# Gates and branch products by token, the merged state turned on TensorE, and 23 unread products in the routing

## The edit

The gates' blocks and the branch chunks are made with `by_token`. The gated branches and their sum (`merged`) so have tokens on the partitions, and TensorE turns each of the four merged pieces into the layout that the output product needs: 8 transposes of 128x128 a piece, two pieces behind chunks 3 and 5 of the last branch block and two ahead of chunks 4 and 6 of the first output block. ScalarE and VectorE read the turned piece in PSUM instead of the merged one in SBUF. The output product's banks move from 0 to 3 to 4 to 7, those of the turned sum and the logits to 0 to 3. In the routing TensorE gets 20 products of 128 columns behind the logits' folding and 3 behind the ranks' products; their result is read by nobody.

```diff
--- before.py
+++ after.py
@@ -66,7 +66,7 @@
 MIX_FROM, GDN_AGAIN, ATT_FROM = 3, 10, 16
 CONV = ("q", "k", "v")
 TAPS = 5
-TOKEN_MAJOR = ("z", "av")
+TOKEN_MAJOR = ("z", "av", "ga", "gd")
 
 
 LEVELS = 6
@@ -442,7 +442,7 @@
         block_out = sem("block_out")
         gdn_sem = {e: sem(f"gdn_{e}") for e in ("dve", "act", "pool", "pe")}
         att_sem = {e: sem(f"att_{e}") for e in ("dve", "act", "pool", "pe")}
-        merge_dve, merge_pool = sem("merge_dve"), sem("merge_pool")
+        merge_dve, merge_pool, merged_turned = sem("merge_dve"), sem("merge_pool"), sem("merged_turned")
         x_again, out_dve = sem("x_again"), sem("out_dve")
         route_in, turned_read = sem("route_in"), sem("turned_read")
         route_pe, route_dve, route_act = sem("route_pe"), sem("route_dve"), sem("route_act")
@@ -900,6 +900,19 @@
                     att_stage(i, s)
 
 
+            def turn_merged(k):
+
+                pe.wait_ge(merge_pool, k + 1)
+                if k < 2:
+                    pe.wait_ge(merge_dve, 12)
+                else:
+                    pe.wait_ge(m_split_l, 2 * (k - 1))
+                for c in range(4):
+                    for t in range(TT):
+                        last = turn(bank(2 - 2 * (k % 2) + c // 2)[:, (c % 2) * T + t * P:(c % 2) * T + t * P + P],
+                                    gate(0, k)[:, 512 * t + c * P:512 * t + c * P + P], ident)
+                last.then_inc(merged_turned, 1)
+
             for k in range(4):
                 b0 = 4 * (k % 2)
                 if k == 0:
@@ -914,16 +927,18 @@
                     for c in range(HEADS):
                         if k == 0:
                             pe.wait_ge(y_split_l, 4 * br + c // 2 + 1)
-                        by_channel(M0 + (2 * k + br) * HEADS + c, b0 + 2 * br, [y[:, c, :] for y in y_part[br]],
-                                   c == 0, c == HEADS - 1)
+                        by_token(M0 + (2 * k + br) * HEADS + c, b0 + 2 * br, [y[:, c, :] for y in y_part[br]],
+                                 c == 0, c == HEADS - 1)
+                        if k == 3 and br and c in (3, 5):
+                            turn_merged((c - 3) // 2)
 
             def turn_sum(k):
 
                 pe.wait_ge(out_dve, 2 * (k + 1))
-                pe.wait_ge(turned_read, k) if k else pe.wait_ge(merge_dve, 16)
+                pe.wait_ge(turned_read, k) if k else pe.wait_ge(m_split_l, 8)
                 for c in range(4):
                     for t in range(TT):
-                        last = turn(bank(4 + c // 2)[:, (c % 2) * T + t * P:(c % 2) * T + t * P + P],
+                        last = turn(bank(c // 2)[:, (c % 2) * T + t * P:(c % 2) * T + t * P + P],
                                     x_sb[:, t, NB * k + c * P:NB * k + c * P + P], ident)
                 last.then_inc(route_pe, 1)
 
@@ -934,18 +949,21 @@
                 for c in range(4 * k, 4 * k + 4):
 
                     g = 64 * (c % 2)
-                    last = mm(bank(6)[g:g + NR, 0:T], w_route[:, c, :], h2T[:, c, :], start=(c < 2), stop=(c >= KC - 2))
+                    last = mm(bank(2)[g:g + NR, 0:T], w_route[:, c, :], h2T[:, c, :], start=(c < 2), stop=(c >= KC - 2))
                 last.then_inc(route_pe, 1)
 
 
-            pe.wait_ge(merge_dve, 12)
             for k in range(4):
-                if k >= 2:
+                if k < 2:
+                    pe.wait_ge(merge_dve, 14 + 2 * k)
+                else:
                     pe.wait_ge(out_dve, 2 * (k - 1))
                 for c in range(KC):
                     if k == 0:
                         pe.wait_ge(m_split_l, c // 2 + 1)
-                    by_token(O0 + KC * k + c, 2 * (k % 2), [h[:, c, :] for h in h_part], c == 0, c == KC - 1)
+                        if c in (4, 6):
+                            turn_merged(c // 2)
+                    by_token(O0 + KC * k + c, 4 + 2 * (k % 2), [h[:, c, :] for h in h_part], c == 0, c == KC - 1)
                     if k and c == 4:
                         turn_sum(k - 1)
                     if k and c == 10:
@@ -953,16 +971,23 @@
             turn_sum(3)
             route_logits(3)
 
+            def keep_busy(n):
+
+                for _ in range(n):
+                    mm(bank(5)[:, 0:P], ones, before, start=True, stop=True)
+
             pe.wait_ge(route_dve, LG_COPIED)
             for t in range(TT):
-                last = mm(bank(7)[:, NR * t:NR * t + NR], lg_T[:, t * P:(t + 1) * P], twice[:, 0:NR], start=True, stop=True)
+                last = mm(bank(3)[:, NR * t:NR * t + NR], lg_T[:, t * P:(t + 1) * P], twice[:, 0:NR], start=True, stop=True)
             last.then_inc(route_pe, 1)
+            keep_busy(20)
             pe.wait_ge(route_dve, MASK_READY)
             mm(bank(1)[:, 0:NE], before, m_mask[:, 0, :], start=True, stop=True)
             mm(bank(1)[:, NE:2 * NE], before, m_mask[:, 1, :], start=True, stop=False)
             mm(bank(1)[:, NE:2 * NE], ones, m_mask[:, 0, :], start=False, stop=True)
             mm(bank(1)[:, 2 * NE:3 * NE], ones, m_mask[:, 0, :], start=True, stop=False)
             mm(bank(1)[:, 2 * NE:3 * NE], ones, m_mask[:, 1, :], start=False, stop=True).then_inc(route_pe, 1)
+            keep_busy(3)
 
             def turn_picks(n):
 
@@ -1273,8 +1298,8 @@
             for k in range(8):
                 if k == 1:
                     feed(O0 + LEAD)
-                act.wait_ge(merge_pool, k // 2 + 1)
-                g = gate(0, k // 2)[:, 512 * (k % 2):512 * (k % 2) + 512].rearrange("p (a n) -> p a n", n=T)
+                act.wait_ge(merged_turned, k // 2 + 1)
+                g = bank(2 - 2 * (k // 2 % 2) + k % 2).rearrange("p (a n) -> p a n", n=T)
                 act_(h_part[0][:, 2 * k:2 * k + 2, :], g, ACT.Copy).then_inc(m_split_h, 1)
 
             rline = Line(act, route_act)
@@ -1689,12 +1714,12 @@
                 dve.wait_ge(chunk_used, O0 + KC * (k + 1))
                 for t in range(TT):
                     y = x_sb[:, t, NB * k:NB * k + NB]
-                    tt_(y, y, bank(2 * (k % 2) + t), ALU.add).then_inc(out_dve, 1)
+                    tt_(y, y, bank(4 + 2 * (k % 2) + t), ALU.add).then_inc(out_dve, 1)
                 if k < 3:
                     feed(O0 + KC * (k + 1) + 5 + LEAD)
 
                 dve.wait_ge(route_pe, 2 * k + 1)
-                tt_(h2T[:, 4 * k:4 * k + 4, :], banks[:, 4:6, :].rearrange("p b (c n) -> p (b c) n", c=2),
+                tt_(h2T[:, 4 * k:4 * k + 4, :], banks[:, 0:2, :].rearrange("p b (c n) -> p (b c) n", c=2),
                     spread(gffn_n[:, 4 * k:4 * k + 4], 4, T), ALU.mult).then_inc(turned_read, 1)
 
 
@@ -1704,12 +1729,12 @@
             rline(V.reciprocal(rstd, rstd))
             dve.wait_ge(route_pe, 8)
             for g in (0, 64):
-                rline(V.tensor_copy(lg_T[g:g + NR, :], bank(6)[g:g + NR, 0:T]))
+                rline(V.tensor_copy(lg_T[g:g + NR, :], bank(2)[g:g + NR, 0:T]))
             assert rline.n == LG_COPIED
 
             dve.wait_ge(route_pe, 9)
             for t in range(TT):
-                rline(stt_(logits[:, t], bank(7)[:, NR * t:NR * t + NR], rstd[:, t:t + 1], bias_r, ALU.mult, ALU.add))
+                rline(stt_(logits[:, t], bank(3)[:, NR * t:NR * t + NR], rstd[:, t:t + 1], bias_r, ALU.mult, ALU.add))
             glog = logits[:, :, 0:NG]
             BIG = 1024.0
 
```

## What the kernel has to compute

```python
p = h @ w_in                       # z, v of the attention, q, k, v, ..., gate_a, gate_d
y_a = gated delta rule of p        # (256, 1024)
y_d = differential attention of p  # (256, 1024)
merged = (jax.nn.sigmoid(gate_a) * (y_a @ w_branch_a)
          + jax.nn.sigmoid(gate_d) * (y_d @ w_branch_d))
x = x + merged @ w_out
# then RMSNorm, logits of 4 groups and 32 experts, top-1 group, top-2 experts in it,
# and the experts: silu(t @ w_gate) * (t @ w_up) @ w_down, weighted and added to x
```

## The kernel as it stood

| what | before |
|---|---|
| profiled execution | 1906.66 us, span 1904.8 us |
| PE busy | 1812.4 us (95%) |
| PE busy from 742 to 834 us (branches) | 91.24 us of 92, granted clock 1.00 |
| PE busy from 834 to 858 us (first output block) | 23.20 us of 24, 1.00 |
| PE busy from 931 to 946.2 us (routing) | 4.47 us of 15.2, granted clock 0.61 |
| PE matmuls of 256 columns, split products | 4224 (3 x 1408) |
| PE matmuls of 512 columns, split products | 768 (3 x 256) |
| PE idle in the experts' gate and up products, waiting for weights | 4.5 us and 2.2 us |
| DMA over most of the experts | 421 GB/s |

### One profiled run, no edit

The page is one execution under the profiler, slowest core; times in us unless marked ns, Lnnn a source line. Parts: engine busy times, 40 slices in busy tenths (PEclk is TensorE's granted clock), DMA queues, the critical chain, the costliest instruction groups (busy, mean ns, idle before and its releaser), DMA issues.

```text
span 1904.8 us, 31016 instructions
## 1 busy us (share of the span) xinstructions
PE 1812.4 (95%) x13305; PEld 1217.6 (64%) x13305; DVE 904.1 (47%) x1495; ACT 535.3 (28%) x876; POOL 77.7 (4%) x52
## 2 busy tenths in 40 slices
PE   7999999999999999999799999999999999999995
PEld 7978998987898999988643444433444434444331
DVE  6865567655546776675423333323323332323234
ACT  5653343533345665454400000000000000000001
POOL 0011020120200000110000000000000000000000
PEclk9999999999999999999899999999999999999997
DMA  6543333433233447757589999999999999999994
GB/s 237 189 143 112 112 112 112 134 112 132 96 129 119 147 146 254 253 204 265 211 352 421 420 421 420 422 422 421 421 421 420 421 421 421 420 421 420 421 421 190
DMA packets 128005, 539.94 MB, mean 283 GB/s; under 512 B 15601, under 2 KB 15867, under 8 KB 78075
## 3 DMA queue, kind: packets, MB, share of 16 engines
q1 hardware_dynamic: 127595, 537.92, 71.9%
q10 hardware_dynamic: 272, 0.01, 0.0%
HBM read 535.80 MB, written 2.10 MB: 282 GB/s over the span
## 4 chain that ended last, share of the span: by engine, by line
PE 44%; DMA 4%; DVE 2%; issue 0%; SPq 0%; ACT 0%; DVEq 0%; ACTq 0%
PE banks L1001 22%; PE banks L1025 10%; PE banks L987 6%; DMA arena<-in_w_exp_up_dram 4%; PE banks L1040 4%; DVE arena L1816 1%; PE banks L1010 1%; PE banks L973 0%; DVE arena L1873 0%; SPq L547 0%; DVE arena L1865 0%; DVE late L1807 0%; PE banks L958 0%; DVE arena L1707 0%; DVE late L1788 0%
## 5 line engine op out<-in xcount | busy, mean ns | idle before, releaser
L659 PE MATMUL banks<-rounded 128*128 128x256 f32 (+1 forms) x1664 | 513.6, 309 | 8.2 <-DVE rounded L1427 4.6
L660 PE MATMUL banks<-rounded 128*128 128x256 f32 (+1 forms) x1664 | 500.7, 301 | 0.0
L661 PE MATMUL banks<-rounded 128*128 128x256 f32 (+1 forms) x1664 | 500.2, 301 | 0.0
L1427 DVE TENSOR_TENSOR rounded<-arena,rounded 128x512 fp32r<-128x512 f32 x480 | 335.6, 720 | 218.6 <-ACT rounded L1141 216.0
L1141 ACT ACTIVATE rounded<-arena 128x512 fp32r<-128x512 f32 x480 | 296.6, 630 | 396.1 <-PE banks L661 394.0
L1001 PE MATMUL banks<-arena 128*64 128x512 f32 x1400 | 367.3, 597 | 4.5 <-DMA arena<-in_w_exp_up_dram 3.4
L659 PEld LDWEIGHTS banks<-rounded 128*128 128x128 f32 x1664 | 320.0, 192 | 30.0 <-issue 10.0
L661 PEld LDWEIGHTS banks<-rounded 128*128 128x128 f32 x1664 | 320.2, 192 | 10.5
L660 PEld LDWEIGHTS banks<-rounded 128*128 128x128 f32 x1664 | 320.3, 192 | 9.2
L1816 DVE SCALAR_TENSOR_TENSOR arena<-banks,arena 128x512 f32<-128x512 f32 x256 | 192.1, 750 | 225.8 <-PE banks L1040 211.8
L1001 PEld LDWEIGHTS banks<-arena 128*64 128x64 f32 x1400 | 108.9, 137 | 184.2 <-issue 182.6
(11 more groups left out here) (258 smaller groups left out, 1153.0 us busy)
## 6 DMA issues: line engine op xcount, KB each, us to landing
arena<-in_w_exp_down_dram SPq DMA_DIRECT2D x89, 1024.0 KB, 26.4
arena<-in_w_in_dram SPq DMA_DIRECT2D x88, 1024.0 KB, 4.9
arena<-in_w_exp_up_dram SPq DMA_DIRECT2D x88, 1024.0 KB, 24.9
arena<-in_w_exp_gate_dram SPq DMA_DIRECT2D x87, 1024.0 KB, 26.0
upper<-in_w_exp_gate_dram SPq DMA_DIRECT2D x41, 1024.0 KB, 26.1
upper<-in_w_exp_up_dram SPq DMA_DIRECT2D x40, 1024.0 KB, 26.1
upper<-in_w_exp_down_dram SPq DMA_DIRECT2D x39, 1024.0 KB, 26.4
arena<-in_w_out_dram SPq DMA_DIRECT2D x16, 1024.0 KB, 5.3
```

Source lines behind the costliest of these rows:

```text
L659: mm(out, lh, rh, start=first, stop=False, skip_group_check=True)
L660: mm(out, lh, rl, start=False, stop=False, skip_group_check=True)
L661: return mm(out, ll, rh, start=False, stop=final, skip_group_check=True)
L1427: tt_(low, unit(m // 4)[:, m % 4, :], high.bitcast(F32), ALU.subtract).then_inc(split_l, 1)
```

## Measured

Change in run time: -0.37%.

The changed kernel takes 1902.15 us, the median of 20 runs (1896.83 to 1904.17). The kernel before takes 1908.24 us, the median of 20 runs (1903.33 to 1912.83). By these medians 6.1 us are gained. The ratio, taken over all the runs, is 0.9963, with a 95% interval of 0.9955 to 0.9972: 7.1 us, between 5.3 and 8.6. The profiled execution took 1902.19 us, its span is 1900.4 us.

A forecast was written before the change was run, and what follows sets the result against it. Ahead of the experts TensorE was taken to bound the kernel, with few waits. The terms -15.9 + 3.8 + 1.7 + 1 - 2 gave -11.4 us: 1897.0 us, between 1892.0 and 1904.0 us.

The forecast's parts named there:

- The case held likeliest: Whole kernel: faster by over 0.5%, chance 0.61; within 0.5% had 0.34 and slower 0.05.
- The branches were to save 5.3 us: Branch products: half as many matmuls save 0.082 us a chunk, 5.3 us over 64 branch chunks.
- The gates were to save 10.6 us: Gate products: half as many matmuls save 0.082 us a chunk, 10.6 us over 128 gate chunks.
- the chains between them: In the gates: the delta rule's and the attention's chains have less product work to hide behind, costing 1 us.
- The transposes: Merged state, at the border to the output product: 32 added transposes cost 3.8 us.
- the late weights: Output product: the last low parts wait for transposes between TensorE's chunks, so chunk 7's weights come late, costing 1.7 us.
- The unread products in the routing: Routing: they win most of 2.6 us in the first 32 gather matmuls, counted as 2 us.
- An earlier start of the experts: Experts: their weights' buffers are freed by the same products, so an earlier start moves their end as much.

## Looking back

### Why the prediction was right in its direction and too large in its size

The forecast was 11.4 us gained, to 1897.0 us within 1892 to 1904; measured are 6.1 us by the medians, to 1902.15 us, and 7.1 us by the ratio (5.3 to 8.6). The case held likeliest, a gain of over 0.5%, did not come: it is 0.28 to 0.45%. The main cause of the gain is that the same streamed columns come in half as many matmuls. A matmul of 256 columns starts 0.120 us behind the last one and one of 512 columns 0.227 us, so each has about 0.013 us beside its columns (two of 256 take 0.240 us, one of 512 takes 0.227), and a chunk takes 1.36 us instead of 1.44. With the gates alone made so the kernel took 1904.88 us, 3.5 us less than before by the medians and 4.6 by the ratio.

The Trainium skill, TensorE: Matmul & The Clock Gate, section "Wait — 56ns, not 53.3ns?", states a fixed cost per matmul beside its columns at the full clock, about 2.5 ns. The trace agrees on the kind of cost; its size is 13 ns here, and the measurement decides.

- **The branches were to save 5.3 us.** Right: they gain 0.64 us in each of eight blocks, 5.1 us.
- **The gates were to save 10.6 us, less 1 us for the chains between them.** This is the step that failed. From the gates' start to the branches 5.9 us are saved, in the changed kernel and with the gates alone changed, where 128 chunks at the steady distances of the matmuls would save 10.2. One term was missing and one too small. The missing one is the return: stages of other products stand between the chunks 47 times, and TensorE comes back from each slower with 512 columns. With unread products put between chunks where nothing waits, one costs 0.205 us by channel and 0.247 us by token, and 47 times the difference are 2.0 us. Around the stages themselves it is somewhat more: summed over 46 of the 47 places, with the waits taken out, the chunks' matmuls fall behind their steady distances by 2.4 us more in the changed kernel than before, 0.05 us a place. The one too small is the waiting: TensorE's waits for the stages grew from 9.1 to 10.7 us in this stretch, 1.6 us, not 1. The last 0.3 us are at the 47th place, near 614 us, where the clock fell to half for 3.4 us in both traces.
- **Nothing was forecast for the clock ahead of the branches.** TensorE always waited 2.1 us there. In the traces of the four kernels with gates by token and this wait, one execution each, the clock fell to half for 3.4 us behind it, in the two with gates by channel it did not. It costs 1.6 us. With the wait filled by unread products it did not fall, and the first branch block took 11.00 us instead of 12.59. Why the same wait has no such effect with gates by channel is not shown, nor that the gates' pace decides it: near 614 us a wait of 2.65 us was followed by a fall in the kernel before, and by none in another kernel with the same gates by channel.
- **The transposes and the late weights were to cost 3.8 and 1.7 us.** Right: 3.5 and 2.0 us. Without the transposes the stretch from the last branch block to the second output block took 5.55 us less, and the kernel 1895.34 us.
- **The unread products in the routing were to give 2 us.** Right in kind, too small: the gather's first 32 matmuls take 3.84 us instead of 6.34 and what stands ahead of it 0.5 us less, 3.0 us. Without the unread products the kernel took 1905.43 us. The Trainium skill, the same page, section "What's actually happening", says that "the default state is throttled, and activity releases the throttle". The trace agrees: the granted clock was at half from 934.4 to 951.5 us before the change, and from 932.6 to 939.4 us after it.
- **An earlier start of the experts was to move their end as much.** Right: 4.47 us at the first expert's weights, 4.4 us at the end. The weights' stream at 421 GB/s sets the end, but it begins with the experts.

The sum by the traces is -5.9 - 5.1 + 1.6 + 3.5 + 2.0 - 3.0 = -6.9 us, against -6.1 us by the medians and -7.1 us by the ratio (-8.6 to -5.3).

### What to carry to other kernels

Where TensorE is full, as here, longer matmuls over the same columns save a fixed time for each matmul that goes, 0.013 us in this kernel, but this steady pace holds only between chunks that follow each other: count how often other work is put between them, and take the cost of a return from a stretch that has it. The kernel before already had blocks by token with stages between them, and their rows would have given it. A faster stretch also moves every later wait, so look at the granted clock behind the short waits too, here of 2.1 us. Unread products in it gave back 1.6 us of clock and took 0.8 us of their own, so they must end with the wait to be worth having, and no gain of the whole kernel was shown for them here.

### What the runs showed of the hardware

- The matmul behind an inserted float32 product has 0.08 to 0.09 us more to the next one, whether 256 or 512 columns wide (0.203 us against 0.120, 0.314 against 0.227), and with 512 columns the next four are slow by 0.001 to 0.009 us each. It is so in each of eight places. Behind a product of the chunks' own type it is 0.06 us more (0.175 and 0.284 us).
- The clock at half came in stretches of 3.4 us or more in parts that are the same in all kernels, at 227.9 and 480.5 us in the execution of the kernel before and at 113.4 and 365.9 us in that of the changed one. Up to the gates' start executions of this same work differed by up to 6.0 us (484.94 and 490.93 us), about as much as the whole change gives. This fits the groups some 5 us apart in the times: in the two traced executions whose time is in the lower group of their kernel the gates began at 484.94 and 485.27 us, in three whose time is in the upper one at 490.35 to 490.93 us. So a single profile's span says little of such a change, and the differences between blocks' starts say more.
- A full weights' stream that ends last does not hide what comes ahead of it: from the first expert's weights to the end were 952.2 to 952.7 us in all traces, whatever the routing did.
